# Turning the columns of the expert_v gathers by eight partitions each, on eight cores of a Trainium2 chip

**Profile.** How to read it: one execution, slowest core, us unless ns; L and a number is a source line. 1 busy time by engine, 2 the same in 40 slices (tenths; PEclk the granted TensorE clock), 3 DMA queues, 4 the chain that set the end, 5 groups by cost and what they waited for, 6 DMA issues and landing times.

```text
span 719.8 us, 8080 instructions; the slowest of 8 cores (705.6 to 719.8 us)
## 1 busy us (share of the span) xinstructions
PE 562.2 (78%) x2684; PEld 364.7 (51%) x2684; DVE 587.8 (82%) x833; ACT 464.0 (64%) x661; POOL 116.2 (16%) x82
## 2 busy tenths in 40 slices
PE   0899899999888989999969998988393275703576
PEld 0767688878656656679835454434252122402122
DVE  2899798897988999889979499988889996299900
ACT  2777977686858888979777597777457510365001
POOL 1000000010010000000000000000277684516800
PEclk9999999999989999999988699999688566955567
DMA  8999999999999999999999999999999999999993
GB/s 249 342 314 336 345 341 344 325 336 347 340 339 323 326 341 340 346 344 334 338 332 345 343 339 342 331 349 341 334 331 341 345 337 322 345 338 337 340 340 133
DMA packets 33816, 237.78 MB, mean 330 GB/s; under 512 B 4446, under 2 KB 4718, under 8 KB 4934
## 3 DMA queue, kind: packets, MB, share of 16 engines
q1 hardware_dynamic: 24352, 174.75, 71.8%
q0 software_dynamic: 9424, 62.54, 25.5%
HBM read 242.16 MB, written 0.26 MB: 337 GB/s over the span
## 4 chain that ended last, share of the span: by engine, by line
PE 36%; DVE 28%; DMA 19%; issue 8%; ACT 6%; POOL 2%; POOLq 0%; SPq 0%; DVEq 0%; ACTq 0%
DVE wlo L1076 11%; DMA raw<-in_units 9%; PE PS L757 6%; PE PS L758 5%; PE PS L767 4%; DMA raw<-in_expert_v,vidx 4%; DMA raw<-in_expert_u,eidx 4%; PE PS L768 4%; ACT whi L455 3%; DVE raw L1419 3%; PE PS L812 3%; DVE same L1464 3%; PE PS L752 2%; PE PS L754 2%; PE PS L753 2%
## 5 line engine op out<-in xcount | busy, mean ns | idle before, releaser
L1076 DVE TENSOR_TENSOR wlo<-raw,whi 128x1024 fp32r<-128x1024 f32 x328 | 388.6, 1232 | 37.2 <-ACT whi L455 17.2
L455 ACT ACTIVATE whi<-raw 128x1024 fp32r<-128x1024 f32 x328 | 332.8, 1053 | 97.3 <-DMA raw<-in_units 28.2
L757 PE MATMUL PS<-whi,xt 128*128 128x512 f32 x288 | 123.0, 427 | 10.3 <-DVE wlo L1076 10.0
L758 PE MATMUL PS<-wlo,xt 128*128 128x512 f32 x288 | 116.6, 405 | 0.0
L757 PEld LDWEIGHTS PS<-whi,xt 128*128 128x128 f32 x288 | 56.1, 195 | 30.8 <-DVE wlo L1076 13.9
L1019 PE MATMUL PS<-same,parts 128*96 128x512 bf16 (+1 forms) x80 | 22.1, 450 | 61.0 <-DVE parts L1439 61.0
L767 PE MATMUL PS<-whi,heads_t 128*64 128x512 f32 x128 | 58.4, 456 | 4.1 <-DVE wlo L1076 3.9
L758 PEld LDWEIGHTS PS<-wlo,xt 128*128 128x128 f32 x288 | 56.2, 195 | 9.3
L768 PE MATMUL PS<-wlo,heads_t 128*64 128x512 f32 x128 | 54.2, 423 | 0.0
L1019 PEld LDWEIGHTS PS<-same,parts 128*96 128x96 bf16 x80 | 12.0, 160 | 74.6 <-DVE parts L1439 63.8
L718 ACT ACTIVATE same<-same 128x2048 bf16<-128x2048 bf16 (+15 forms) x32 | 35.0, 1096 | 18.1 <-DVE same L1464 18.1
(11 more groups left out here) (279 smaller groups left out, 897.8 us busy)
## 6 DMA issues: line engine op xcount, KB each, us to landing
raw<-in_units SPq DMA_DIRECT2D x164, 1024.0 KB, 11.5
xs<-in_x_seq SPq DMA_DIRECT2D x2, 1024.0 KB, 9.2
x<-in_x_own POOLq DMA_DIRECT2D x1, 256.0 KB, 6.3
raw<-in_expert_v,vidx POOLq DMA_INDIRECT x16, 22.9
out<-out_sb SPq DMA_DIRECT2D x1, 256.0 KB, 2.0
raw<-in_expert_u,eidx POOLq DMA_INDIRECT x15, 25.4
const<-in_consts SPq DMA_DIRECT2D x1, 200.0 KB, 11.9
const<-in_consts SPq DMA_DIRECT2D x1, 176.0 KB, 8.4
```

The source lines that it names most:

```text
L455: act.activation(whi[:, u % HI, :], raw[:, n % RAW, (u % 2) * HW:(u % 2 + 1) * HW], ACT.Copy).then_inc(hi_made, 1)
L757: pe.matmul(PS[:, b % 2, :], x, vh, start=first, stop=False)
L758: mm = pe.matmul(PS[:, b % 2, :], x, vl, start=False, stop=last)
L1076: dve.tensor_tensor(wlo[:, u % LO, :], raw[:, n % RAW, (u % 2) * HW:(u % 2 + 1) * HW], whi[:, u % HI, :].bitcast(F32), ALU.subtract).then_ ...
```

**Old kernel.**

- time, median of 3 runs: 720.5 us (720.13 to 725.04)
- the profiled execution: 721.49 us; span of its slowest core 719.8 us
- spans of cores 0 to 7: 719.8, 712.7, 713.6, 705.6, 712.8, 716.6, 710.4, 711.4 us
- busy share, slowest core: DVE 82%, PE 78%, ACT 64%, POOL 16%
- DMA: 237.78 MB, mean 330 GB/s; queue 0 (the gathers) 62.54 MB
- one dot product of the gathers, VectorE L1419: 2287 ns
- merging the second half of a quad, TensorE L1019: 6.74 us (x28, at 695.65)
- end of the slowest core: last TensorE products 1.97 us (L1039), copy 0.69 us (L1487), store 2.0 us

**Computes.**

```python
def peer(x, w_q, sub_keys, expert_u, expert_v):
    q = (xt @ w_q).reshape(T, P_HEADS, 2, P_HALF)
    s = jnp.einsum('thcd,ckd->thck', q, sub_keys).astype(jnp.float32)
    v1, i1 = lax.top_k(s[:, :, 0], P_TOPK)
    v2, i2 = lax.top_k(s[:, :, 1], P_TOPK)
    cand = (v1[..., :, None] + v2[..., None, :]).reshape(T, P_HEADS, P_TOPK * P_TOPK)
    best, pos = lax.top_k(cand, P_TOPK)
    e_idx = ...                      # number of the expert, 0 to 16383
    g = jax.nn.softmax(best, axis=-1)
    def block(args):
        xb, eb, gb = args
        u = expert_u[eb]
        act = jax.nn.gelu(jnp.einsum('thkd,td->thk', u, xb).astype(jnp.float32), approximate=False)
        return jnp.einsum('thk,thkd->td', (gb * act).astype(xb.dtype), expert_v[eb])
```

**Modification.** For column k, the row numbers (`vidx`) and the mask (`last`) of the expert_v gathers are moved to partition p + 8k (modulo 128), so that partition p of column k's buffer receives the row that belonged to partition p - 8k. The comparison side is turned with them: the name rows come from a product with a turned identity, and the triangle `upto` is turned in the same way. The row numbers and masks are built by VectorE in `choice` as before, go through one small TensorE product per column into PSUM (`place`), and are copied out by VectorE two dot products later (`keep`). The expert_u gathers keep their order. `out_sb` moves onto a buffer that is free by then.

```diff
+LANES = 8
-            away = sb(late, "away", [P, QUADS, TOP])
-            upto = sb(late, "upto", [P, P])
+            choice = sb(late, "choice", [P, QUADS, TOP, 2])
+            upto = sb(late, "upto", [P, 2, P])
+            ident_twice = sb(late, "ident_twice", [P, 2, P])
-            out_sb = sb(late, "out_sb", [P, BLK])
+        out_sb = ev[:, 0, :]
+        def rotated(pair, k):
+            return pair.rearrange("p a c -> p (a c)")[:, P - LANES * k:2 * P - LANES * k]
-            pool.affine_select(upto[:], upto[:], [[1, P]], ALU.is_ge, 0.0, base=0, channel_multiplier=-1
+            pool.affine_select(upto[:], upto[:], [[0, 2], [1, P]], ALU.is_ge, 0.0, base=0, channel_multiplier=-1
                                ).then_inc(upto_set, 1)
+            pool.wait_ge(const_in, 16)
+            for i in range(2):
+                pool.tensor_copy(ident_twice[:, i], ident).then_inc(ident_set, 1)
@@ def name_columns(a): TensorE
+                else:
+                    pe.wait_ge(ident_set, 2)
-                                       name[:, a, k:k + 1].to_broadcast([P, P]), ident, start=True, stop=True)
+                                       name[:, a, k:k + 1].to_broadcast([P, P]), rotated(ident_twice, k), start=True, stop=True)
+            def place(a, g):
+                n = 4 * a + g
+                pe.wait_ge(chosen, n + 1)
+                if n >= 2:
+                    pe.wait_ge(v_ready, n - 1)
+                for k in range(4 * g, 4 * g + 4):
+                    mm = pe.matmul(PS[:, 1 + g % 2, 2 * (k % 4):2 * (k % 4) + 2], rotated(ident_twice, k),
+                                   choice[:, a, k, :], start=True, stop=True)
+                mm.then_inc(placed, 1)
@@ the loop over a quad's halves: TensorE
+                    if g == 0:
+                        place(a, 0)
+                        place(a, 1)
                     merge(a, g)
                     merge(a, g + 1)
+                    if g == 0:
+                        place(a, 2)
+                        place(a, 3)
@@ def choose(a, g): VectorE
-                dve.tensor_scalar(last[:, a, at], copies[:, a, at], 1.0, None, ALU.is_equal)
-                step(dve.tensor_scalar(away[:, a, at], copies[:, a, at], 1.0, float(EXPERTS), ALU.is_gt, ALU.mult))
-                dve.tensor_tensor(vidx[:, a, at], away[:, a, at], name[:, a, at], ALU.add).then_inc(v_ready, 1)
+                dve.tensor_scalar(choice[:, a, at, 1], copies[:, a, at], 1.0, None, ALU.is_equal)
+                step(dve.tensor_scalar(choice[:, a, at, 0], copies[:, a, at], 1.0, float(EXPERTS), ALU.is_gt, ALU.mult))
+                dve.tensor_tensor(choice[:, a, at, 0], choice[:, a, at, 0], name[:, a, at], ALU.add).then_inc(chosen, 1)
+            def keep(a, g):
+                at = slice(4 * g, 4 * g + 4)
+                dve.wait_ge(placed, 4 * a + g + 1)
+                both = PS[:, 1 + g % 2, 0:8].rearrange("p (k c) -> p k c", c=2)
+                dve.tensor_copy(last[:, a, at], both[:, :, 1])
+                dve.tensor_copy(vidx[:, a, at], both[:, :, 0]).then_inc(v_ready, 1)
@@ def later_copies(a, k): VectorE
-                dve.scalar_tensor_tensor(same[:, at:at + P], names[:, k * P:(k + 1) * P], mine, upto[:], ALU.is_equal,
+                dve.scalar_tensor_tensor(same[:, at:at + P], names[:, k * P:(k + 1) * P], mine, rotated(upto, k), ALU.is_equal,
@@ def quad(a): VectorE, after dot product n
                     if n in (4, 5, 8, 9):
                         choose(a, (4, 5, 8, 9).index(n))
+                    if n in (6, 7, 10, 11):
+                        keep(a, (6, 7, 10, 11).index(n))
```

More of the change, by code:

```diff
@@ L298, in block_program @@
             sem("parts_set"), sem("merge_mm"), sem("merge_sb"), sem("merge_turned"))
+        ident_set, chosen, placed = sem("ident_set"), sem("chosen"), sem("placed")
         dve_step, act_step = sem("dve_step"), sem("act_step")
@@ L376, in _ @@
             sp.wait_ge(out_sum, 1)
-            sp.dma_start(out_d, out_sb[:]).then_inc(out_stored, 16)
+            sp.dma_start(out_d, out_sb).then_inc(out_stored, 16)
             sp.wait_ge(out_stored, 16)
@@ L1486, in _ @@
             dve.wait_ge(v_used, QUADS * TOP)
-            dve.tensor_copy(out_sb[:], PS[:, 0, :]).then_inc(out_sum, 1)
+            dve.tensor_copy(out_sb, PS[:, 0, :]).then_inc(out_sum, 1)
 def constants(core):
```

**Effect.** Run time stayed within half a per cent, down by 0.31%.

| | before | after |
|---|---|---|
| time, median of 22 runs each | 720.53 us | 718.82 us |
| ratio of after to before | | 0.9969 (95% interval 0.9955 to 0.9984) |
| spans of cores 0 to 7, one execution each | 719.8, 712.7, 713.6, 705.6, 712.8, 716.6, 710.4, 711.4 | 717.7, 707.8, 710.2, 707.3, 708.6, 709.2, 709.0, 712.3 |

The change makes the kernel 0.31% faster, 2.2 us by the ratio (1.2 to 3.2 us). The forecast was 716.0 us, 4.5 us less. In some runs the cores of one die run at a lower clock and end later; the ratios leave these runs out, the medians in the table do not.

What follows compares the result with a forecast made beforehand. PEER was taken as bound by DMA on core 0: levelling the engines offers 7.6 us, less about 3 us of tail left for chance, a gain of 4.6 us, with added work mostly off the path; 716.0 us, range 712.8 to 720.8.

Steps and rivals of the forecast that it cites:

- What bounds the end: End of PEER on core 0: DMA bounds it; engines finish unevenly, the last expert_v transfer of 30.57 us landing at 714.5.
- The step that failed: expert_v gathers on core 0: turning moves each eight-partition block through all engines and levels the load, gaining 4.6 us.
- the 3 us left for chance: DMA tail of core 0: about 3 us allowed because repeated experts stay uneven by chance after turning.
- the 7.6 us that the falling share seemed to offer: DMA tail of core 0: level engines would end at 706.9 and not 714.5, which is 7.6 us.
- The added work: Mostly off the path: row numbers 4.6 us later, PSUM copies 1.4 us of VectorE, perhaps half a microsecond returned.
- The way to the other side: expert_v gathers: another partition pattern, no levelling, engines run dry; about 3 us added, 723.5 us; slower by over 1% 0.04.

**Why the prediction was right on what bounds the end and wrong on how far the turning levels it.**

**What bounds the end: right.** The prediction read from the falling DMA share of core 0 that its sixteen DMA engines carry unequal numbers of expert_v rows and that the kernel ends with the busiest. The runs bear it out in both directions. On one chip, with one program text and only the amounts of turning changed, the busiest engine of core 0 carried 250, 230 or 219 rows, and the kernel took 1.0077, 0.9979 and 0.9972 of before, which has 240. The step from 250 to 230 is clear (7.3 us on core 0, 5.6 to 8.5), the one from 230 to 219 is not. On another chip tables with 240 and 220 rows left core 0 at 719.7 and 716.1 us. The other cores, which don't set the end, show it too: on the chip of the 250 rows the median span of core 5 went from 713.7 to 709.3 us with the change, as its busiest engine went from 233 to 216 rows.

**The main cause of the outcome.** The change takes 10 rows off the busiest engine of core 0 (240 to 230), not the 23 that would level it (240 to 216.6). At 0.31 us a row this is 3.1 us, and in the two traces the tail of core 0 (its last landing less the end that level engines would have) shrank by just that, from 7.6 to 4.5 us. The time fell by 2.2 us (1.2 to 3.2). That the two traces give nearly the same, 2.1 us (spans 719.8 and 717.7), is partly luck: PEER began 1.8 us later in the second, and the last TensorE products took 1.10 us at a granted clock of 1.00 instead of 1.97 us at 0.50. The clock of these last products differs between the traces (1.10 to 1.97 us in eight of them), and the forecast had no term for it.

**The step that failed.** "Repeats stay uneven by chance; I leave about 3 us of tail for that. Gain: 4.6 us on core 0, which stays the slowest." This took the turning to level everything but chance. The tail left was 4.5 us (5.3 on another chip), the gain in the trace 3.1 us, in the time 2.2 us. Two things were missing.

First, the tie between partitions and engines. The forecast assumed eight neighbouring partitions on an engine; the traces fit blocks of four, with p and p + 32 on one engine. Turning by multiples of 8 then never moves a row between an even block and an odd one, so that engines 0, 2, 4, ... keep the same 1766 rows of core 0 and engines 1, 3, 5, ... the same 1700: levelling by halves. The even half has 220.8 rows an engine, 4 above the mean of all, which is 1.3 us; the forecast put this at nothing. Chance adds 9 more for the busiest, 2.9 us, so the 3 us left for chance were about right. With eight neighbours on an engine the busiest would have had 225 rows; by fours it has 230, and these 5 rows are 1.5 us. Two other turnings bear the tie out. One that is level by eights (218 rows) and not by fours (240) left core 0 at 719.7 us, where before had 718.8. One that has 250 rows by fours, but by eights 236 and so fewer than before, made the kernel 5.5 us slower.

Second, part of the tail isn't accounted for by rows. For the change it is small, 0.4 us in one trace and 1.2 in the other, beside 4.1 for the rows. But with all engines of core 0 between 213 and 219 rows one engine still ended 4.0 us after the mean, and the kernel took 0.9972 of before. So even perfect levelling doesn't give the 7.6 us that the falling share seemed to offer. The Trainium skill, "DMA: Bandwidth & Descriptors", section "Latency and other measured facts", says that engines 7 and 15 are usually slower than the others in traces. The traces here don't bear it out: 1 us added for these two in the count by fours makes the fit to the end times a little worse (0.74 us against 0.71). Which engine the late one is stays open.

**The added work: right, as far as it was measured.** The forecast said that later row numbers cost nothing, since the engines are fed by gathers issued earlier. The first expert_v gather of the second quad left 5.7 us later (1.8 us of it because PEER started later in that execution), and the DMA share in 640 to 660 us stayed at 1.00. The start of that quad's expert_u gathers was put 0.5 us later and is 0.66 us later, counted from PEER's start. With all of the change's code and no turning the kernel took 1.0007 of before (0.9967 to 1.0046) and core 0 took 719.4 us against 718.8: a cost of some 0.6 us is possible and not shown. It would close most of the gap between 3.1 us for the rows and 2.2 us of time.

**The way to the other side** (another pattern of partitions, no levelling, engines running dry, 723.5 us): the pattern was another, but the mean share of the engines stayed at 1.00 where the row numbers came later, and turning by 8k still took 10 of the 23 rows off the busiest engine. With columns turned so that one engine of core 0 carries 250 rows the kernel took 723.34 us, where before took 717.74 on that chip: this is what an unlucky pattern costs.

**What stays open.** Why one engine of core 0 ends 3 us later than its rows account for once the rows are level (with the other table that levels by fours two engines end 2.5 and 3.1 us after the mean, where the rows account for 1.0); and why 10 rows more than before cost 5.5 us (3.9 to 7.2) where 10 rows less gave 1.5 to 2.2. Where both kernels have the added work, 20 rows were worth 7.3 us on core 0 between 250 and 230, and on another chip 3.3 us between 240 (nothing turned, 719.4 us) and 220 (716.1 us), so one price of a row doesn't fit both. The 0.31 us is that of the end of the span; at a share of 1.00 and 336 GB/s, as in 640 to 660 us before, a row of 8 KB takes an engine 0.39 us. Some cost of the added work, and a late engine that happens to be the one with 250 rows, would do both, but that is only argued. The clock of the last products accounts for about 0.9 us of such differences in single traces; how it falls out over the runs isn't known.

**What to carry to other kernels.**

When a gather leaves out rows, count the rows of each DMA engine and not the bytes: the transfer ends with its busiest engine, and the mean DMA share falling in steps at the end of the span is how the profile shows this. Know which partitions share an engine before choosing a permutation; one whose step is twice the block mixes only every second engine. And price such a change by the busiest engine with its new rows, not by the distance to the level end, since a part of the tail stays when the rows are level. When two traces are compared, split the difference into where the stage began, the tail, and what runs after the last landing: here they were 1.8 us lost, 3.1 gained and 0.9 gained.

**What the runs showed of the hardware.**

- An indirect DMA that leaves out rows doesn't share the others out anew: a turning of the destination partitions alone, with the same rows and bytes, moved the time from 0.9972 to 1.0077 of before.
- Blocks of four partitions, p and p + 32 on one engine within each half of 64, fit the end times of the engines better than eight neighbours (0.71 against 0.99 us), the run that levels by eights alone gained nothing, and one whose busiest engine has fewer rows than before by eights (236) and more by fours (250) took 5.5 us more.
- The last engine takes 0.31 us for a row of 8 KB (2.46 us for eight). It isn't faster alone than beside the others: the last three landings of before are 2.46 to 2.47 us apart at shares of 0.13 and 0.05, and after the change 418 GB/s at a share of 0.99 (703 to 706 us) is 26.4 GB/s an engine, 0.31 us a row as well. In 640 to 660 us, at 336 to 342 GB/s and a share of 1.00, a row takes 0.38 to 0.39 us.
- The same eight last TensorE products took 1.10 us where the granted clock was 1.00 (2.4 GHz) and 1.97 us where it was 0.50 (1.2 GHz).
- One engine of core 0 ended 3 us late beside its rows in the level case (4.0 against 0.7 us from the mean); it limits what levelling gave there.
